# Two attentions on TensorE: the two heads of a tile taken as a pair

### Which function is being tuned?

```python
s_win = jnp.einsum('bnqhgd,bnkhd->bnhgqk', qb, kb)
s_win = jnp.where(band_mask(nb, S)[None, :, None, None], s_win, NEG_INF)
s_ctx = jnp.einsum('bnqhgd,bchd->bnhgqc', qb, kz)
p = jax.nn.softmax(jnp.concatenate([s_win, s_ctx, s_sink], axis=-1), axis=-1)
o = (jnp.einsum('bnhgqk,bnkhd->bnqhgd', p[..., :nk], vb)
     + jnp.einsum('bnhgqc,bchd->bnqhgd', p[..., nk:nk + C], vz))
...
o_c = jnp.einsum('bgrtc,bgcd->bgrtd', masked_softmax(s_c, cmp_end[None, :] <= t_idx[:, None]), vc)
...
o = g[..., 0:1] * o_c + g[..., 1:2] * o_s + g[..., 2:3] * o_w
...
s = jnp.concatenate([jnp.einsum('bhcd,bhpd->bhcp', qc, k_own), ...], axis=-1) * ATTN_SCALE
```

### What does the change do?

The items are listed so that the two halves of a tile follow each other (same queries, same branch). TensorE goes by pairs of items: the scores of both, the turns of both (of the pair two before), then the outputs of both (of the pair three before) with their chunks alternating between the heads. Score banks go from three to four, banks for turned probabilities from three to two, slots for scores from four to six or eight and for copied probabilities from two to four. The other engines keep their order by item; ScalarE copies one item later, and the stores of a finished tile come two items later.

```diff
@@ -177,7 +177,6 @@
     ps_s = mem.enter_context(nc.psum_tensor("ps_s", [P, 4, 512], F32))
     ring = [gate_tmp[:, 0, :], gate_tmp[:, 1, :], prod[:, 0, :], prod[:, 1, :]]
     pair_slots = [gate_tmp, prod]
-    score_slots = [gate_tmp[:, 0, :], gate_tmp[:, 1, :], sq[:, 0, :], sq[:, 1, :]]
     b1 = ExitStack()
     h1 = [sb(f"h{j}", [P, NC, T2], F32R, b1) for j in range(2)]
     wide = sb("wide", [P, 2, 2, S + 2], F32, b1)
@@ -293,10 +292,10 @@
     Item = namedtuple("Item", "q k n mask sink neg_sink weight v tile half qt first last open close")
     items1, items2 = [], []
     for tile in range(NC):
-        for half in range(2):
-            head = (tile // 4) * 8 + half * 4 + tile % 4
-            kvh = head // 4
-            for qt in range(2):
+        for qt in range(2):
+            for half in range(2):
+                head = (tile // 4) * 8 + half * 4 + tile % 4
+                kvh = head // 4
                 rws = slice(half * HD, (half + 1) * HD)
                 items1.append(Item(
                     q1[rws, tile, qt * P:(qt + 1) * P], k1[rws, kvh // 2, :], T2, band[:, qt, :],
@@ -304,40 +303,50 @@
                     [v_tok1[:, kt, kvh * HD:(kvh + 1) * HD] for kt in range(4)],
                     tile, half, qt, True, True, half == 0 and qt == 0, half == 1 and qt == 1))
     for tile in range(4):
-        for half in range(2):
-            head = half * 4 + tile
-            rws = slice(half * HD, (half + 1) * HD)
-            for qt in range(2):
-                n = (qt + 1) * P
-                qs = qk[rws, tile, qt * P:(qt + 1) * P]
-                wgt = [branch[:, qt, 3 * head + b:3 * head + b + 1] for b in range(3)]
-                items2.append(Item(qs, kc[rws, :], 15, causal[:, S + 15 * qt:S + 15 * qt + 15], None, None, wgt[0],
-                                   [v_cmp[:, half * HD:(half + 1) * HD]], tile, half, qt, True, False,
-                                   half == 0 and qt == 0, False))
-                for b, (kt_, vc_) in enumerate(((12, 0), (13, P))):
-                    items2.append(Item(qs, qk[rws, kt_, 0:n], n, causal[:, S - n:S], None, None, wgt[1 + b],
-                                       [v_tok2[:, kt, vc_ + half * HD:vc_ + half * HD + HD] for kt in range(2)],
-                                       tile, half, qt, False, b == 1, False, b == 1 and half == 1 and qt == 1))
+        for qt in range(2):
+            n = (qt + 1) * P
+            for b in range(3):
+                for half in range(2):
+                    head = half * 4 + tile
+                    rws = slice(half * HD, (half + 1) * HD)
+                    qs = qk[rws, tile, qt * P:(qt + 1) * P]
+                    wgt = branch[:, qt, 3 * head + b:3 * head + b + 1]
+                    if b == 0:
+                        items2.append(Item(qs, kc[rws, :], 15, causal[:, S + 15 * qt:S + 15 * qt + 15], None, None, wgt,
+                                           [v_cmp[:, half * HD:(half + 1) * HD]], tile, half, qt, True, False,
+                                           half == 0 and qt == 0, False))
+                    else:
+                        vc_ = P * (b - 1)
+                        items2.append(Item(qs, qk[rws, 11 + b, 0:n], n, causal[:, S - n:S], None, None, wgt,
+                                           [v_tok2[:, kt, vc_ + half * HD:vc_ + half * HD + HD] for kt in range(2)],
+                                           tile, half, qt, False, b == 2, False, b == 2 and half == 1 and qt == 1))
     for j in range(4):
-        for half in range(2):
-            rws = slice(half * HD, (half + 1) * HD)
-            for qt in range(2):
-                n = (qt + 1) * P
+        for qt in range(2):
+            n = (qt + 1) * P
+            for half in range(2):
+                rws = slice(half * HD, (half + 1) * HD)
                 c = S + (2 * j + half) * HD
                 items2.append(Item(qk[rws, 4 + j, qt * P:(qt + 1) * P], qk[rws, 8 + j, 0:n], n, causal[:, S - n:S],
                                    None, None, None, [v_tok2[:, kt, c:c + HD] for kt in range(2)],
                                    4 + j, half, qt, True, True, half == 0 and qt == 0, half == 1 and qt == 1))
-    Attention = namedtuple("Attention", "items hid b kept closed")
-
-    def attention_plan(items, hid, b, kept):
+    Attention = namedtuple("Attention", "items hid b kept closed scores probs")
+
+    def attention_plan(items, hid, b, kept, scores, probs):
         closed, n = [], 0
         for it in items:
             closed.append(n)
             n += it.close
-        return Attention(items, hid, b, kept, closed)
-    att1 = attention_plan(items1, hid1, 0, 0)
-    att2 = attention_plan(items2, hid2, len(items1), NC)
-    turned = [ps_g[:, 3, :], ps_s[:, 2, :], ps_s[:, 3, :]]
+        return Attention(items, hid, b, kept, closed, scores, probs)
+
+
+    att1 = attention_plan(items1, hid1, 0, 0,
+                          [gate_tmp[:, 0, :], gate_tmp[:, 1, :], sq[:, 0, :], sq[:, 1, :],
+                           *(q_raw[:, 2 * j:2 * j + 2, :].rearrange("p a n -> p (a n)") for j in range(2))],
+                          [prod[:, 0, :], prod[:, 1, :], ssum[:, 0, :], ssum[:, 1, :]])
+    att2 = attention_plan(items2, hid2, len(items1), NC,
+                          [t_[:, j, n:n + S] for n in (0, S) for t_ in (gate_tmp, sq) for j in range(2)],
+                          [prod[:, j, n:n + S] for n in (0, S) for j in range(2)])
+    turned = [ps_s[:, 2, :], ps_s[:, 3, :]]
 
 
     consts_in = sem("consts_in")
@@ -567,40 +576,47 @@
 
             def scores(i):
                 it = a.items[i]
-                if i >= 3:
-                    pe.wait_ge(i_max, a.b + i - 2)
-                pe.matmul(ps_g[:, i % 3, 0:it.n], it.q, it.k, start=True, stop=True).then_inc(i_scores, 1)
+                if i >= 4:
+                    pe.wait_ge(i_max, a.b + i - 3)
+                pe.matmul(ps_g[:, i % 4, 0:it.n], it.q, it.k, start=True, stop=True).then_inc(i_scores, 1)
 
             def turn_probs(i):
                 it = a.items[i]
                 pe.wait_ge(i_normed, a.b + i + 1)
-                if i >= 3:
-                    pe.wait_ge(i_copied, a.b + i - 2)
+                if i >= 2:
+                    pe.wait_ge(i_copied, a.b + i - 1)
                 for k in range(-(-it.n // P)):
                     w = min(P, it.n - k * P)
-                    mm = pe.transpose(turned[i % 3][0:w, k * P:(k + 1) * P],
-                                      score_slots[i % 4][:, k * P:k * P + w], ident)
+                    mm = pe.transpose(turned[i % 2][0:w, k * P:(k + 1) * P],
+                                      a.scores[i % len(a.scores)][:, k * P:k * P + w], ident)
                 mm.then_inc(i_turned, 1)
 
-            def outputs(i):
-                it = a.items[i]
+            def outputs(pair):
+                two = (2 * pair, 2 * pair + 1)
+                it = a.items[two[0]]
                 w = min(P, it.n)
-                pe.wait_ge(i_copied, a.b + i + 1)
-                if it.open and a.closed[i] >= 2:
-                    pe.wait_ge(i_kept, a.kept + a.closed[i] - 1)
+                pe.wait_ge(i_copied, a.b + two[1] + 1)
+                if it.open and a.closed[two[0]] >= 2:
+                    pe.wait_ge(i_kept, a.kept + a.closed[two[0]] - 1)
                 last = -(-it.n // P)
                 for k in range(last):
-                    mm = pe.matmul(ps_s[it.half * HD:(it.half + 1) * HD, a.closed[i] % 2, it.qt * P:(it.qt + 1) * P],
-                                   it.v[k], prod[0:w, i % 2, k * P:(k + 1) * P],
-                                   start=(it.first and k == 0), stop=(it.last and k == last - 1))
-                mm.then_inc(i_out, 1)
-            for s in range(N + 5):
-                if s < N:
-                    scores(s)
-                if 0 <= s - 3 < N:
-                    turn_probs(s - 3)
-                if 0 <= s - 5 < N:
-                    outputs(s - 5)
+                    for i in two:
+                        it = a.items[i]
+                        mm = pe.matmul(ps_s[it.half * HD:(it.half + 1) * HD, a.closed[i] % 2,
+                                            it.qt * P:(it.qt + 1) * P],
+                                       it.v[k], a.probs[i % 4][0:w, k * P:(k + 1) * P],
+                                       start=(it.first and k == 0), stop=(it.last and k == last - 1))
+                        if k == last - 1:
+                            mm.then_inc(i_out, 1)
+            for t_ in range(N // 2 + 3):
+                if t_ < N // 2:
+                    scores(2 * t_)
+                    scores(2 * t_ + 1)
+                if 0 <= t_ - 2 < N // 2:
+                    turn_probs(2 * t_ - 4)
+                    turn_probs(2 * t_ - 3)
+                if 0 <= t_ - 3 < N // 2:
+                    outputs(t_ - 3)
             pe.wait_ge(i_kept, a.kept + a.items[-1].tile + 1)
 
         def attn_layer():
@@ -1040,9 +1056,10 @@
             def top(i):
```

(31 more changed lines are left out.)

### Where does the old version spend its time?

How to read it: one execution, slowest core, us unless ns; L and a number is a source line. 1 busy time by engine, 2 the same in 40 slices (tenths; PEclk the granted TensorE clock), 3 DMA queues, 4 the chain that set the end, 5 groups by cost and what they waited for, 6 DMA issues and landing times. The chain is left out here.

```text
span 2459.1 us, 35571 instructions
## 1 busy us (share of the span) xinstructions
PE 2312.9 (94%) x14610; PEld 2030.3 (83%) x14610; DVE 1482.0 (60%) x2461; ACT 1067.9 (43%) x1740; POOL 120.2 (5%) x83
## 2 busy tenths in 40 slices
PE   5999999999899999999999988969996999999998
PEld 3988889998898888998888985569996975588998
DVE  4765775667566677565677565535654554455555
ACT  4522225644652223563222454554544444334444
POOL 1000001100200000110000020010000010000000
PEclk9999999999899999999999987989997995589999
DMA  6545554455354555444555442014655420034553
GB/s 269 189 159 201 186 162 166 149 194 182 112 184 163 199 181 169 162 158 169 181 198 176 158 159 86 1 52 162 234 187 183 155 103 18 1 102 145 186 174 135
DMA packets 70781, 378.21 MB, mean 154 GB/s; under 512 B 7486, under 2 KB 12478, under 8 KB 43994
## 3 DMA queue, kind: packets, MB, share of 16 engines
q1 hardware_dynamic: 67824, 369.91, 43.5%
q10 hardware_dynamic: 2794, 6.02, 0.7%
HBM read 374.85 MB, written 1.05 MB: 153 GB/s over the span
## 5 line engine op out<-in xcount | busy, mean ns | idle before, releaser
L487 PE MATMUL ps_g<-h,w_hi 128*128 128x256 f32 (+1 forms) x4288 | 1003.9, 329 | 13.7 <-DVE h L930 9.4
L842 DVE TENSOR_TENSOR w_lo<-w_raw,w_hi 128x1024 fp32r<-128x1024 f32 (+2 forms) x614 | 689.1, 1124 | 462.3 <-ACT w_hi L1355 461.6
L1355 ACT ACTIVATE w_hi<-w_raw 128x1024 fp32r<-128x1024 f32 (+2 forms) x614 | 592.6, 969 | 627.7 <-PE ps_g L487 522.2
L487 PEld LDWEIGHTS ps_g<-h,w_hi 128*128 128x128 f32 x4288 | 729.3, 192 | 88.5 <-issue 13.8
L487 PE MATMUL ps_g<-h,w_lo 128*128 128x256 f32 (+1 forms) x2144 | 703.0, 328 | 0.0
L487 PE MATMUL ps_g<-hid,w_hi 128*128 128x256 f32 (+1 forms) x2368 | 497.9, 309 | 3.0 <-DVE y L985 2.0
L487 PEld LDWEIGHTS ps_g<-h,w_lo 128*128 128x128 f32 x2144 | 412.3, 192 | 35.5
L487 PEld LDWEIGHTS ps_g<-hid,w_hi 128*128 128x128 f32 x2368 | 388.0, 193 | 26.4 <-DVE w_lo L842 2.5
L487 PE MATMUL ps_g<-hid,w_lo 128*128 128x256 f32 (+1 forms) x1184 | 364.1, 307 | 0.0
L487 PE MATMUL ps_g<-b_h,w_hi 128*128 128x256 f32 x1504 | 276.8, 287 | 8.1 <-DVE b_h L930 7.8
L487 PEld LDWEIGHTS ps_g<-b_h,w_hi 128*128 128x128 f32 x1504 | 236.8, 193 | 11.4 <-issue 9.9
(11 more groups left out here) (245 smaller groups left out, 1857.1 us busy)
## 6 DMA issues: line engine op xcount, KB each, us to landing
w_raw<-in_gu SPq DMA_DIRECT2D x130, 1024.0 KB, 4.9
mod_raw<-in_w_mod SPq DMA_DIRECT2D x128, 512.0 KB, 3.7
w_raw<-in_conv_cu SPq DMA_DIRECT2D x16, 1024.0 KB, 4.8
w_raw<-in_dn00b SPq DMA_DIRECT2D x16, 768.0 KB, 4.2
w_raw<-in_dn01b SPq DMA_DIRECT2D x16, 768.0 KB, 4.2
w_raw<-in_dn10b SPq DMA_DIRECT2D x16, 768.0 KB, 4.2
w_raw<-in_conv_out SPq DMA_DIRECT2D x8, 1024.0 KB, 4.9
w_raw<-in_w_in_a SPq DMA_DIRECT2D x8, 1024.0 KB, 4.8
```

The lines of the kernel that those rows point to most:

```text
L487: mm = pe.matmul(at, w[wp][:, k, m * P:(m + 1) * P], acts[ap][:, k, cs], start=(k == 0 and n == 0 and not (one_bank and m)), stop=(k == kc ...
L842: dve.tensor_tensor(w_lo[u % 2][:, cols], w_raw[u % 2][:, cols], w_hi[u % 2][:, cols].bitcast(F32), ALU.subtract).then_inc(lo_made, 1)
L1355: act.activation(w_hi[u % 2][:, cols], w_raw[u % 2][:, cols], ACT.Copy).then_inc(hi_made, 1)
```

### How long did it take before?

| | |
|---|---|
| median of 3 runs | 2453.49 us |
| the profiled execution's own time | 2460.38 us |
| its span in the trace | 2459.1 us |
| PE (TensorE matmul) busy | 2312.9 us, 94% |
| PEld (weight load) busy | 2030.3 us, 83% |
| DVE (VectorE) busy | 1482.0 us, 60% |
| ACT (ScalarE) busy | 1067.9 us, 43% |
| POOL (GpSimd) busy | 120.2 us, 5% |
| first attention: first scores to last outputs start | 1517.0 to 1609.1 us |
| second attention: first scores to last outputs start | 2037.0 to 2169.2 us |

### What was expected?

TensorE was taken to bound both attentions. Savings of 24 us in the first and 34 in the second sum to 58; with 8 given back, 2403 us was forecast, 2378 to 2438 for 8 in 10.

### Did it help?

Change in run time: -3.4%.

The kernel took 2368.22 us (median of 4 runs, 2364.29 to 2377.2) against 2454.4 us for the kernel before: a ratio of 0.9656, 95% interval 0.9642 to 0.967, or by that ratio 84 us less. One of the four runs behind the 2454.4 us was a slow one, of 2575.68 us; the ratio is of fast runs alone.

The account below looks back on a forecast made before the run.

Parts of the forecast that it names:

- TensorE sets the pace in both attentions: Both attentions: TensorE, busy 20.00 of 20 us, limits; its savings shorten the kernel until VectorE and ScalarE become the limit.
- heads side by side overlap, but only in part: Attentions' matmuls: four score passes take the time of three, sixteen output passes of nine, eight of five.
- no row of the kernel before could show what adjacency gives: Profile of both attentions: heads never stand side by side before, so the overlap had to be assumed; no size.
- turns and changes between kinds of matmul cost what they did before: Attentions on TensorE: turns stay at 1.16 us a pair in the first; fewer changes of kind add nothing to the sum.
- what would remain without any overlap: Both attentions: without parallel passes only fewer changes between kinds of matmul gain, perhaps 15 us, near 2438 us.
- First attention, 24 us: First attention: a pair falls from 5.46 to 3.98 us, 1.48 less; over 16 pairs 24 us.
- The forecast allowed 8 for both attentions: Both attentions: 8 us given back for VectorE and ScalarE coming close and gaps in the chain between engines.
- Second attention, 34 us: Second attention, clock 0.50: a pair of 5.34 us loses 0.57 on scores, 0.84 on outputs, 26% of 132 us.
- the feared way: First attention: waits drop the clock to 0.50, adding some 35 us; second gains only 20; 2468 us; slower had chance 0.04.

### Why was the prediction right in its cause and wrong in its size?

**The main cause.** The kernel became 84 us shorter, where 50 were forecast (2403 us, with a range of 2378 to 2438), because the two heads of a pair ran at the same time on TensorE: their scores, which use different halves of the rows (64*128 in the timeline), took 1.06 us a pair against 1.91 with both items on the same half, and their outputs, which use different halves of the columns (128*64), 1.02 against 1.89. After the change the passes of a pair's scores start in twos, at 1554.85 and 1554.86 us and at 1555.38 and 1555.39 (a pass is one of the two matmul instructions of a product in float32). With pairs made of two items of the same half, one item's outputs behind the other's, and the rest alike, the kernel took 2424.44 us in place of 2368.22: by the ratios to the kernel before, 52 of the 84 us. The other 32 come from taking two items at a time, read as TensorE changing half as often between scores, turns and outputs (4.82 against 5.32 us a pair in the first attention).

**That TensorE sets the pace in both attentions**: right. It was busy 92.03 of 92.50 and 131.81 of 132.50 us, and what it saved there shortened the kernel: in the traces the attentions became 85.8 us shorter, the kernel by the ratio of its runs 84.

**That heads side by side overlap, but only in part** (four passes of scores in the time of three, sixteen of outputs in that of nine, eight in that of five): this step failed. The overlap is whole. The scores of a pair take 1.06 us, where 1.59 was forecast, sixteen passes of outputs 1.02, where 1.23 was, and at clock 0.50 scores 1.15 and eight passes of outputs 1.06, where 1.72 and 1.40 were. The scores decide this: pairs of the same half took 1.91 us for them, and three quarters of that would be 1.43. For the alternating outputs such pairs took 1.89, nine sixteenths of which is 1.06, so there the fewer changes of kind make up most of the miss. When one head's chunks were all put ahead of the other's, sixteen passes took 1.51 us against 1.89 for heads of the same half, and the second head's first pass started at 1558.67 us, with the first head's fifth (1558.66) and ahead of three that stand before it in the program. So passes of different halves did not start in program order here. That passes of the two heads run side by side at all was an assumption of the forecast; the 1.06 against 1.91 us shows it for this kernel.

**That no row of the kernel before could show what adjacency gives**, as its heads never stand side by side: not so. At the start of its first attention the scores of three items follow each other with nothing between, and the third is of the other half:

```profile
1516.95 3.78 PE L572 MATMUL ps_g<-y 64*128 64x512 f32 x6 [2.50 <-DVE y L1118]
```

Its six passes start at 1516.95, 1516.97, 1517.97, 1517.98, 1518.82 and 1519.67 us, in four steps where the partial overlap would need five. Passes of one half and as many columns start 0.43 us apart or more in the same-half pairs, so it must be the two of the other half, the last in the program, that run beside the first two. So the whole overlap, out of program order, stood in the trace of before.

**That turns and changes between kinds of matmul cost what they did before**: this step failed too. The term was left out of the sum and named only as what would remain without any overlap, 15 us, a figure worked out from no row. With pairs of the same half it measured 32 us. In the first attention three changes fewer gave 0.50 us a pair, about 0.17 a change at clock 1.00. That time lies at the borders of groups: passes of outputs start 0.11 us apart, but the next group starts 0.20 after the last of them; what TensorE does in it, no run shows.

**First attention, 24 us**: measured 26.9, near, but by two misses that cancel. TensorE's own work fell to 3.11 us a pair, not 3.98; but in every other pair TensorE waits for ScalarE's copies, which free the banks of turned probabilities, and the mean pair is 3.73. The 0.62 us of that, over 16 pairs, are 10 us given back. The forecast allowed 8 for both attentions; the second gave back 10.4 more (waits listed between 2010 and 2080 us). Neither VectorE nor ScalarE is full while TensorE waits (28.18 of the 35 us from 1530 on, each), and the change cut the banks of turns from three to two; whether a third would remove these waits was not tried.

**Second attention, 34 us**: measured 58.9, and this is where the forecast fell short. A pair with 256 keys was to lose 26%. From start to start at clock 0.50 it went from 5.62 us (twice 1.15 for scores, 0.61 for turns and 1.05 for outputs) to 3.25 (1.15, 1.04 and 1.06), 42% less, and 42% of 132 us is 56. The forecast's 5.34 for the pair before was also misread: it has the turns of an item with a single chunk, and the outputs up to their modelled end (1.12 us; 1.09 for 1.02 in the first attention). That moves the sums by little.

**The clock**: the feared way was a fall in the first attention; its mean there was 0.93 (0.90 before). That TensorE's waits inside the attention would lower it was an assumption, which no run shows: from 1530 to 1565 us the clock was 1.00, with TensorE busy 30.40 of the 35 us. In the second it rose from 0.50 to 0.74. This cannot be the main cause: the overlap is seen whole at 0.50 (1.15 us for the scores of two items, and for those of one before). Put together from the times at clock 0.50 (12 pairs with 256 keys at 1.15 + 1.04 + 1.06, 12 with 128 at 0.73 + 0.62 + 0.62, 8 with 15 at 0.54 + 0.53 + 0.62 us), TensorE's work there would be 76 us without a wait, against 132.2 before and 73.3 measured. By this estimate 56 of the 58.9 us come without the clock, and what its rise gave went for the most part into the waits; it was worked out, not run. Why it rose is open. With one item's turns put between the two scores of each pair, TensorE was busy all the time and the clock stayed at 0.50; with the scores side by side it was busy 62.85 of 73.70 us and the clock rose.

**The two parts of the change**: with the scores of a pair apart again, one item's turns between them, the kernel took 2412.74 against 2368.22 us. Putting one head's chunks of outputs behind the other's cost nothing that the timed runs can tell (2370.02 us), though it lengthened the outputs of the first attention from 1.02 to 1.51 us a pair: TensorE had waits there to spare. For this kernel's time the heads' being next to each other counts, not the alternation of chunks.

### What carries over to other kernels?

Where matmuls contract over 64 partitions or write 64, look whether neighbours on TensorE use the same half: putting independent ones of different halves next to each other nearly halved their time here (1.91 to 1.06 us for the scores of a pair), in fp32, with the same instructions. Group by kind as well (the scores of a pair, then its turns, then its outputs): each change of kind cost about 0.17 us here, at clock 1.00. Before counting the whole saving, look at what TensorE will then wait for; here that took 0.62 us a pair back in the first attention. And look at the first and last items of a loop in the trace: there the order can differ from the steady stretch, and show what a change of order gives.

### What was not expected of the hardware?

- Two fp32 products of two passes each, in program order first one head's passes and then the other's, took the time of one (1.06 us for four passes of 512 columns, 1.91 on the same half); the passes started in twos.
- With the heads' outputs one after the other, four passes of 128 columns a head overlapped whole (1.06 us at clock 0.50, as when alternating), eight a head only in part (1.51 us against 1.02 when alternating and 1.89 on the same half, at clock 1.00): the second head's first pass started with the first head's fifth.
- The granted clock of the second attention rose to 0.74 in the mean when TensorE's busy time fell from 131.81 of 132.50 to 62.85 of 73.70 us.
